# Attention's first pairs: scores, centring and masks in another order, and no filler products

### Which function is being tuned?

```python
def context_attention(q, k, v):            # the prompt: 128 queries, 128 keys, 12 heads
    s = jnp.einsum('bqhd,bkhd->bhqk', qi, k).astype(jnp.float32) * ATTN_SCALE
    p = jax.nn.softmax(s, axis=-1).astype(v.dtype)
    return jnp.einsum('bhqk,bkhd->bqhd', p, v)

def neighbourhood_attention(q, k, v, ctx_k, ctx_v, rpb):   # the latent tokens
    ...
    s_loc = jnp.einsum('bnqhd,brnkhd->bhnqrk', q_row, k_blk) * ATTN_SCALE + bias[None]
    s_loc = jnp.where(col_valid[:, :, None, :], s_loc, MASK_VALUE)
    ...                                    # one softmax over s_loc and the cached keys

def conv_module(glu_a, glu_b, conv_w, conv_b, ln_g, ln_b):
    u = depthwise_conv(glu_a * jax.nn.sigmoid(glu_b), conv_w, conv_b)
    mu = jnp.mean(u, axis=-1, keepdims=True)
    var = jnp.mean(jnp.square(u - mu), axis=-1, keepdims=True)
    u = (u - mu) * lax.rsqrt(var + LN_EPS) * ln_g + ln_b
    return jax.nn.silu(u)
```

### What was edited?

TensorE's order: the scores of pair 1 come before the last two products of the mean; the turned cache keys and the variance each come one step later; the eight filler products of the loop are gone. VectorE's order: the mask of bias tile 1 follows that of tile 0 ahead of the loop (before: inside it, at head 6), the centring comes two heads later, the row copy of the variance too. ScalarE's squares and cache copies come one step later. Four loads of bias tile 1 are issued by GpSimd's queue, no longer by SyncE's.

```diff
-TURN_BUSY = {2: 2, 4: 2, 6: 2, 8: 2}
@@ SyncE
             bias_rows(sp, 1, 0)
-            bias_rows(sp, 1, 1)
             sp.wait_ge(s_blk, DONE[P_OUT - 1])
@@ GpSimd
             bias_rows(pool, 0, 1)
+            bias_rows(pool, 1, 1)
             pool.wait_ge(s_blk, DONE[P_OUT - 1])
@@ TensorE
                     pe.wait_ge(s_knc, 2)
-                keep_busy(TURN_BUSY.get(u, 0), ps[:, 2 + u % 2, 0:P])
                 pe.wait_ge(s_nr, u + 1)
...
             for m in range(NP + 2):
-                if m < NP:
+                if m < NP and m != 1:
                     scores(m)
                 if m == 0:
                     conv_mean((1,))
                     new_keys()
+                    scores(1)
                     conv_mean((2, 3))
...
-                if m in (2, 3):
-                    cached(m - 2)
-                if m == 4:
+                if m in (3, 4):
+                    cached(m - 3)
+                if m == 5:
                     conv_var()
@@ ScalarE
-                if m == 2:
+                if m == 3:
                     ac.wait_ge(s_ccen, 1)
                     AC(csq, cbuf, ACT.Square).then_inc(s_csq, 1)
-                if m in (2, 3):
-                    cached(m - 2)
+                if m in (3, 4):
+                    cached(m - 3)
@@ VectorE
                     mask(0)
+                    mask(1)
...
             for u in range(len(ATT) + 5):
-                if u in (6, 12):
-                    mask(u // 6)
+                if u == HA:
+                    mask(2)
...
-                if u == 2:
+                if u == 4:
                     conv_center()
-                if u == 10:
+                if u == 12:
                     conv_row()
```

### Where does the old version spend its time?

The page is one execution under the profiler, slowest core; times in us unless marked ns, Lnnn a source line. Parts: engine busy times, 40 slices in busy tenths (PEclk is TensorE's granted clock), DMA queues, the critical chain, the costliest instruction groups (busy, mean ns, idle before and its releaser), DMA issues.

```text
span 2112.6 us, 41494 instructions
## 1 busy us (share of the span) xinstructions
PE 2045.4 (97%) x17788; PEld 1806.3 (86%) x17788; DVE 1204.7 (57%) x2074; ACT 738.2 (35%) x1298; POOL 229.6 (11%) x381
## 2 busy tenths in 40 slices
PE   5999999999899999999999999999999999999997
PEld 3579999876677877788999999999999998887886
DVE  2337648865668796545566455556546544445544
ACT  3232222223554444224432332323323333333333
POOL 1001000001245453100000000000000000000001
PEclk9999999999999999999999999999999999999999
DMA  9998767665010100733444444444434446343341
GB/s 362 368 349 296 275 233 285 226 223 167 3 37 4 32 10 28 279 122 136 156 164 160 135 154 166 140 144 170 145 136 170 139 132 244 122 134 125 121 139 60
DMA packets 206055, 342.85 MB, mean 162 GB/s; under 512 B 15997, under 2 KB 139699, under 8 KB 203760
## 3 DMA queue, kind: packets, MB, share of 16 engines
q1 hardware_dynamic: 194560, 301.59, 41.4%
q0 software_dynamic: 11312, 38.61, 4.9%
HBM read 332.62 MB, written 10.31 MB: 162 GB/s over the span
## 4 chain that ended last, share of the span: by engine, by line
PE 89%; DVE 4%; DMA 3%; ACT 1%; issue 1%; SPq 1%; POOL 1%; DVEq 0%; ACTq 0%; POOLq 0%
PE ps L902 25%; PE ps L903 25%; PE ps L904 25%; DMA ring<-in_w_mod_dram 3%; PE ps L945 2%; PE ps L1161 1%; PE ps L1169 1%; PE ps L1152 1%; PE ps L1286 1%; PE ps L915 1%; SPq L584 1%; PE ps L1179 0%; PE ps L1250 0%; PE ps L1106 0%; PE ps L1228 0%
## 5 line engine op out<-in xcount | busy, mean ns | idle before, releaser
L1856 DVE TENSOR_TENSOR w_split<-ring,w_split 128x1024 fp32r<-128x1024 f32 (+1 forms) x392 | 476.7, 1219 | 538.7 <-ACT w_split L1508 537.3
L1508 ACT ACTIVATE w_split<-ring 128x1024 fp32r<-128x1024 f32 (+1 forms) x392 | 411.4, 1052 | 842.5 <-PE ps L904 762.3
L902 PE MATMUL ps<-h_split,w_split 128*128 128x384 f32 x1776 | 595.9, 336 | 0.7 <-DVE h_split L2313 0.7
L904 PE MATMUL ps<-h_split,w_split 128*128 128x384 f32 x1776 | 593.4, 334 | 0.0
L903 PE MATMUL ps<-h_split,w_split 128*128 128x384 f32 x1776 | 593.4, 334 | 0.0
L902 PEld LDWEIGHTS ps<-h_split,w_split 128*128 128x128 f32 x1776 | 333.4, 188 | 8.3 <-issue 8.3
L903 PEld LDWEIGHTS ps<-h_split,w_split 128*128 128x128 f32 x1776 | 333.4, 188 | 0.0
L904 PEld LDWEIGHTS ps<-h_split,w_split 128*128 128x128 f32 x1776 | 333.4, 188 | 0.0
L902 PE MATMUL ps<-w_split,h_split 128*128 128x512 f32 (+1 forms) x528 | 200.0, 379 | 0.3 <-DVE w_split L1856 0.2
L904 PE MATMUL ps<-w_split,h_split 128*128 128x512 f32 (+1 forms) x528 | 196.0, 371 | 0.0
L903 PE MATMUL ps<-w_split,h_split 128*128 128x512 f32 (+1 forms) x528 | 196.0, 371 | 0.0
(11 more groups left out here) (406 smaller groups left out, 2572.6 us busy)
## 6 DMA issues: line engine op xcount, KB each, us to landing
ring<-in_w_up_dram SPq DMA_DIRECT2D x88, 1024.0 KB, 4.9
ring<-in_w_in_dram SPq DMA_DIRECT2D x46, 1024.0 KB, 7.4
ring<-in_w_down_dram SPq DMA_DIRECT2D x44, 1024.0 KB, 5.5
ring<-in_w_mod_dram SPq DMA_DIRECT2D x64, 512.0 KB, 7.5
ring<-in_w_mod_dram SPq DMA_DIRECT2D x32, 1024.0 KB, 5.6
arena<-in_w_mod_dram POOLq DMA_DIRECT2D x32, 512.0 KB, 5.1
ring<-in_w_out_dram SPq DMA_DIRECT2D x16, 1024.0 KB, 5.6
consts<-in_w_mod_dram POOLq DMA_DIRECT2D x64, 256.0 KB, 4.5
```

Of the source, the lines that this page charges most:

```text
L902: mm(o_, lh, rh, start=start, stop=False)
L904: return mm(o_, ll, rh, start=False, stop=stop)
L1508: AC(wh[k % SPLITS][:, 0:width(n)], arrived(n), ACT.Copy).then_inc(s_hi, 1)
L1856: V.tensor_tensor(wl[k % SPLITS][:, 0:w], arrived(n), wh[k % SPLITS][:, 0:w].bitcast(F32), ALU.subtract).then_inc(s_lo, 1)
```

### How long did it take before?

| | before |
|---|---|
| median of 3 runs | 2116.18 us (2114.0 to 2116.77) |
| the profiled execution, time / span | 2114.4 / 2112.6 us |
| PE busy | 2045.4 us (97%) |
| DVE busy | 1204.7 us (57%) |
| ACT busy | 738.2 us (35%) |
| mean granted TensorE clock | 0.995 |

### Faster or slower?

Change in run time: +0.14%.

The changed kernel takes 2118.27 us (median of 20 runs, 2114.59 to 2121.97), the kernel before 2115.45 us in the same rounds: a ratio of 1.0014, 95% interval 1.0008 to 1.0020. It is slower, by some 3 us, where a gain of 2.4 us was forecast.

A forecast was written before the change was run, and what follows sets the result against it. The prediction took a chain hopping between TensorE and VectorE to bound the prompt's six pairs, some 25 us. Mask 1.67 plus fillers 1.2 made 2.9, less 0.5 left 2.4 us: 2113.8 us, range 2110.8 to 2116.8.

The forecast's parts named there:

- behind the loop the order is the same, so the gain reaches the end: After the loop of the prompt's pairs: unchanged order there was expected to let the 2.4 us gain reach the end.
- the half of the fillers' time that was to come back: Three filler groups on the loop's chain, 2.35 us; half counted, 1.2 us, because TensorE then waits for the same pair's softmax.
- this fall of the clock: Without fillers, the wait behind the centring may lower TensorE's clock, 0.52 for 3 us before; with late mask about 2119 us.
- a late second mask: Ahead of the loop: the second mask waits for its loads and delays the first softmax; with longer low clock about 2119 us.
- Early scores, later centring: In the loop: pair 1's early scores bring first products sooner, but centring makes about the same wait one pair later; counted nothing.
- the row copy stood on the chain: In the loop: TensorE now waits for the later row copy; 0.5 us taken off the gain.
- 1.67 us for the mask: Mask of bias tile 1 leaves the loop's chain for VectorE's idle 8.66 us ahead, if its four loads land in time; 1.67 us.

### Why was the prediction wrong?

The forecast was a gain of 2.4 us (2113.8 us, range 2110.8 to 2116.8); the kernel lost 3 us and left the range at the top.

**The main cause is where TensorE's program is cut into blocks.** The program comes by DMA in packets of 16 KB, 256 instructions each (140 packets in the profile, for some 36,000 instructions of TensorE); such a portion is called a block here, and an instruction's number is its place in the program. Taking out eight filler products took 28 instructions out of it, so every later block end falls between other products than before. In the recurrent part, 200 and 330 us later, two of them now fall inside dense rows of small products, and TensorE pauses there 0.95 and 0.94 us in one profile, 1.70 and 1.21 us in a second one, always before the same two products. With 28 empty instructions at the start of TensorE's program and nothing else changed, every later instruction has its old number again, and the kernel took 2114.65 us where it had taken 2118.27 and 2117.56: ratios to the kernel before of 1.0000 (0.9991 to 1.0009) against 1.0014 (1.0008 to 1.0020) and 1.0010 (1.0001 to 1.0018). In the old order without fillers the same 28 instructions brought it from 2119.02 to 2115.50 us, ratios of 1.0017 (1.0008 to 1.0025) and 1.0003 (0.9994 to 1.0012). Each taken against the kernel before in its own rounds, the shifted numbers cost 2.5 to 3.1 us, in both orders, more than the whole forecast gain. By stage: over three profiles with shifted numbers the recurrent part took 262.94 to 265.09 us, over five with the old numbers 260.20 to 262.75; the means are 2.6 us apart.

What the pauses wait for: in the changed kernel's profile the instruction queue's packet landed at 714.88 and 845.05 us, and TensorE went on 1.45 and 1.36 us later. The other profiles agree: of the 13 pauses of 0.3 us or more at block ends of the recurrent part, over all eight profiles (from the start of the load or product before to the start of the next product), each ended 1.2 to 1.5 us after a packet of that queue had landed. The old numbers aren't free of them, but theirs are at most 0.55 us. The two packets of the changed kernel had started 1.6 and 2.7 us behind the block end before them, most others about 1 us. Parameters and a 1 MB piece of the output weights were being loaded at those times; that these loads held the packets up fits, but no run moved them.

The Trainium skill, "Runtime: NRT & Kernel Launch", section "Instruction fetch mechanics", says that each engine's sequencer fetches its program in 16 KiB blocks of 256 instructions by a DMA queue of its own and that crossing a block end is mostly hidden. The spacing agrees with this trace (29 times 256 between the pauses, 16 KB to a packet). "Mostly hidden" holds for most block ends of the recurrent part, and not for two of them, at 0.45 to 1.70 us each over three profiles.

**The step that failed** is "behind the loop the order is the same, so the gain reaches the end". The order was the same, but the place of every later instruction in its block was not, and that was no term of the sum; it measured 2.5 to 3.1 us. A second term was mis-sized as well, the half of the fillers' time that was to come back.

**The fillers.** They were counted as 2.35 us on the chain, half of which (1.2 us) would come back. They also seem to keep the clock up. With them the prompt's six pairs ran at 0.93 and 0.92 of full speed in two profiles; without them at 0.92, 0.85, 0.85, 0.86, 0.78 and 0.78 in six. The size: the changed kernel took 21.28 us for these pairs in a profile at 0.92 and 23.80 us in one at 0.78, 2.5 us for one program, all that was won there. In time of the whole, with the instruction numbers held: in the new order the kernel without fillers took 1.0 us longer than with them when the 28 empty instructions stood at the start, and 2.2 us longer when they stood in the loop; in the old order 0.7 us longer (each against the kernel before in its own rounds). All three comparisons point the same way, and in none are the intervals of the ratios apart; by these medians taking the fillers out won nothing.

The forecast named this fall of the clock as a risk and priced it together with a late second mask, at about 2119 us. The 2118.27 us measured lie near that by chance: the mask wasn't late, and with the numbers held the kernel without fillers wasn't clearly slower than the kernel before (2114.65 and 2116.24 us).

**The order of the loop.** Early scores, later centring and the mask ahead of the loop did what was forecast: the mask left the chain, its loads came in time, the row copy stood on the chain with 0.48 us (0.5 us had been taken off for it), and the centring still held TensorE 2.13 us, one pair later. The forecast's sum for this part, 1.67 us for the mask less 0.5, is 1.2 us; with fillers and numbers as before the new order took 2114.05 us, 1.2 us less than the kernel before in those rounds, which is not clear of noise (ratio 0.9993, 0.9984 to 1.0001).

**What was chance.** The profiles of before and after differ by 3.69 us in the first 508 us, where TensorE's program is the same. In a second profile of the changed kernel that stage took 507.67 us, less than the 508.09 us of the kernel before.

**Still open.** Behind the second pause the clock fell as well (14 products in 1.76 us where 16 had taken 1.09). That happened in all three profiles with shifted numbers, but also in two of five with the old ones, which had no pause there. The two longest pauses of a profile come to 1.4 to 2.9 us with the shifted numbers and to 0.9 us or less with the old ones, so how much of the loss is the pause and how much the clock after it isn't settled. Why these packets came late isn't either.

### What carries over to other kernels?

When instructions are added to or taken out of an engine's long unrolled program, everything behind them moves in its blocks of 256; here, on TensorE, 28 of them moved the whole by some 3 us in 2115. A change of a tenth of a per cent is judged only when this is held fixed, by as many empty instructions where the engine waits anyway. The sign of it here were pauses without a releaser, in the middle of equal products, at numbers a multiple of 256 apart. A filler that costs a microsecond may be paying for itself by the clock: look at the granted clock of the stretch in more than one profile before it is taken out.

### What did the runs show of the hardware that was not expected?

- A pause of TensorE at a block end of its program: up to 1.70 us from product to product, at the same instruction in all three profiles of kernels with the shifted numbers, while its length varies between executions (0.45, 0.95 and 1.70 us at number 14785). Pauses of 0.3 us or more at the block ends of the recurrent part ended 1.2 to 1.5 us after an instruction packet had landed.
- An empty waiting instruction (two satisfied waits) costs TensorE 0.106 us: 28 of them took 2.9 us.
- One program's first 508 us took 507.67 and 511.78 us in two executions, with granted clocks of 1.00 and 0.98.
